# New SSM states summed by ScalarE and POOL, ten more weight pieces in three passes, constants later in the load order

## What was changed

The new states' sums leave VectorE: ScalarE copies each product from PSUM to SBUF (`copy_sums`), and POOL adds it to the decayed state (`new_states` on POOL). The ten pieces with u = 32 to 41 have all four blocks in three passes instead of three. The constants are loaded after the piece u = 4 instead of after u = 2, and ScalarE makes the high part of piece u = 4 in two halves, for which TensorE waits one by one. On VectorE the last convolution comes one slot earlier, `weighted_rows` one slot later (after the last gate's input), and the first half of the mixed activations' low part one slot earlier; the squares of y are written to `tok` instead of `xdt`.

```diff
 WARM = 12
+STATE_SUMS = ((0, 3), (2, 0))
...
-SPLIT_BLOCKS = [0, 0, 0, 2] + [4] * 13 + [3] * 4 + [4] * 6 + [3] * 15 + [4, 4, 3] * 7 + [4] * 12
+SPLIT_BLOCKS = [0, 0, 0, 2] + [4] * 13 + [3] * 4 + [4] * 6 + [3] * 5 + [4] * 10 + [4, 4, 3] * 7 + [4] * 12
 assert len(SPLIT_BLOCKS) == UNITS
...
 HI_COUNT = [sum(1 for v in SPLIT_UNITS if v <= u) for u in range(UNITS)]
+IN_HALVES = END["a1"] + 1
+HI_DONE = [HI_COUNT[u] + (u >= IN_HALVES) for u in range(UNITS)]
 FIFTH_HI = END["gate5"] + 4
...
             if SPLIT_BLOCKS[u]:
-                e.wait_ge(w_hi, HI_COUNT[u])
+                e.wait_ge(w_hi, HI_DONE[u])
                 cols = slice((UB - SPLIT_BLOCKS[u]) * BANK, UB * BANK)
...
                 load(x_pre_in[:, ks], ins["x_pre"][:, ks], f"x_pre_landed{h}")
-            unit(2)
+            for u in range(2, 5):
+                unit(u)
             load(consts[:, :], ins["consts"], "consts_landed")
-            for u in range(3, RAW):
+            for u in range(5, RAW):
                 unit(u)
...
+            def new_states(n):
+                h_old = (h_pre, h0)[n]
+                for g in range(2):
+                    hv = h_old[:, g * BANK:(g + 1) * BANK]
+                    pool.wait_ge(sem("h_decayed"), 2 * n + g + 1)
+                    pool.wait_ge(sem("h_summed"), 2 * n + g + 1)
+                    pool.tensor_tensor(hv, hv, tok[:, STATE_SUMS[n][g]], ALU.add).then_inc(sem("h_new"), 1)
+
             def gain_first_half():
...
             plan = {-2: [clear], 4: [hist_of_a], 5: [line_starts(0)], 6: [line_starts(1)], 9: [line_starts(2)],
-                    15: [seg_rhs], 16: [mask_c, mask_ws], 29: [lambda: decay_state(0)], 31: [lambda: decay_state(1)], 38: [line_f_starts], UNITS: [gain_first_half]}
+                    15: [seg_rhs], 16: [mask_c, mask_ws], 29: [lambda: decay_state(0)], 31: [lambda: decay_state(1)], 32: [lambda: new_states(0)], 33: [lambda: new_states(1)], 38: [line_f_starts], UNITS: [gain_first_half]}
             for u, n in TAPS_POOL.items():
...
                 cols = slice((UB - SPLIT_BLOCKS[u]) * BANK, UB * BANK)
-                act.activation(w_part(u, 0)[:, cols], raw(u)[:, cols], ACT.Copy).then_inc(w_hi, 1)
+                for cols in (slice(0, 2 * BANK), slice(2 * BANK, UB * BANK)) if u == IN_HALVES else (cols,):
+                    act.activation(w_part(u, 0)[:, cols], raw(u)[:, cols], ACT.Copy).then_inc(w_hi, 1)
...
                 move(outs["gmlp_v_s"], tok[NP_:R, 1], "stored_v")
+
+            def copy_sums(n):
+
+                for g in range(2):
+                    act.wait_ge(sem(("hp_sum", "hs_sum")[n]), g + 1)
+                    if n == 1 and g == 1:
+                        act.wait_ge(sem("h_new"), 1)
+                    act.activation(tok[:, STATE_SUMS[n][g]], (st, tr)[n][g], ACT.Copy).then_inc(sem("h_summed"), 1)
...
                 act.wait_ge(sem("y_diag"), 1)
-                act.activation(xdt, yv, ACT.Square, accum_out=stat(SS_Y, R)).then_inc(sem("y_sq"), 1)
+                act.activation(tok[0:R, 2:4].rearrange("p a n -> p (a n)"), yv, ACT.Square, accum_out=stat(SS_Y, R))\
+                    .then_inc(sem("y_sq"), 1)
...
                 24: [hi_gm], 26: [silu_c], 27: [lambda: gate(0, 4)],
-                30: [lambda: gate(4, 6), squares_y, root_y], 31: [hi_y], 37: [store_states, load_final_g],
+                30: [lambda: gate(4, 6), squares_y, root_y], 31: [hi_y], 32: [lambda: copy_sums(0)], 33: [lambda: copy_sums(1)], 37: [store_states, load_final_g],
                 END["ssm1"] - 1: [lambda: hi_mixed(0)], END["ssm1"] + 1: [lambda: hi_mixed(1)],
...
                 if first_split < UB:
-                    pe.wait_ge(w_hi, HI_COUNT[u])
+                    pe.wait_ge(w_hi, HI_DONE[u] - (u == IN_HALVES))
                 for wp, xp in PASSES:
...
                     for j, (name, k) in blocks[first_split:]:
+                        if u == IN_HALVES and (wp, xp) == PASSES[0] and j == UB // 2:
+                            pe.wait_ge(w_hi, HI_DONE[u])
                         if (wp, xp) == PASSES[0]:
...
                 pe.wait_ge(sem("mixed"), h + 1)
-                pe.wait_ge(sem("h_new"), 4)
+                pe.wait_ge(sem("h_summed"), 4)
                 turn(tr[h], gates[:, h * BANK:(h + 1) * BANK], R).then_inc(sem("mx_turned"), 1)
...
                     scaled(h, tr[h], "ssm_g", "y_turned", "y_hi", 8 + 4 * h, "y_scaled", "y_lo")
-
-            def new_states(n):
-                h_old, sums = ((h_pre, "hp_sum"), (h0, "hs_sum"))[n]
-                for g in range(2):
-                    hv = h_old[:, g * BANK:(g + 1) * BANK]
-                    dve.wait_ge(sem("h_decayed"), 2 * n + g + 1)
-                    dve.wait_ge(sem(sums), g + 1)
-                    dve.tensor_tensor(hv, hv, (st, tr)[n][g], ALU.add).then_inc(sem("h_new"), 1)
...
                 11: [lambda: [conv_x(i) for i in (8, 9)]], 12: [lambda: x_weighted(0), lambda: x_weighted(1)],
-                13: [lambda: x_weighted(2), lambda: x_weighted(3), lambda: conv_x(10)], 14: [lambda: conv_x(11)],
+                13: [lambda: x_weighted(2), lambda: x_weighted(3), lambda: conv_x(10), lambda: conv_x(11)],
                 17: [lambda: x_weighted(4), lambda: x_weighted(5)], 18: [norm_v], 19: [lambda: x_weighted(6), lambda: x_weighted(7)],
                 22: [gated_mix], 24: [norm_c], 25: [lambda: lo_of(by_block(pre[0], R), 0, "gm_hi", 1, "gm_lo")],
-                27: [lambda: lo_of(br_f[:, 4:8], 4, "c_hi", 1, "c_lo")], 28: [y_rows, weighted_rows], 31: [split_y],
-                32: [lambda: new_states(0)], 33: [lambda: new_states(1), rstd_s],
+                27: [lambda: lo_of(br_f[:, 4:8], 4, "c_hi", 1, "c_lo")], 28: [y_rows], 29: [weighted_rows], 31: [split_y],
+                33: [rstd_s],
             }
...
             s1, w1 = END["ssm1"], END["wo1"]
-            plan.setdefault(s1 - 1, []).insert(0, lambda: lo_of(by_block(tr[0], R), 0, "mx_hi", 1, "mx_lo"))
+            plan.setdefault(s1 - 2, []).insert(0, lambda: lo_of(by_block(tr[0], R), 0, "mx_hi", 1, "mx_lo"))
             plan.setdefault(s1 + 1, []).append(lambda: lo_of(by_block(tr[1], R), 4, "mx_hi", 2, "mx_lo"))
...
             plan.setdefault(w1 - 1, []).append(lambda: split_x2(1))
...
```

## The program it belongs to

```python
def layer(x, hist_a, h_ssm, hist_ssm, hist_ffn, lp):
    h = rmsnorm(x, norm1_g)
    proj = h @ w_in
    a1, a2, z, xbc, dt_raw, u, v = jnp.split(proj, [o1, o2, o3, o4, o5, o6], axis=-1)
    ga = a1 * jax.nn.sigmoid(a2)
    ca, new_hist_a = causal_dwconv(hist_a, ga, conf_conv_w, conf_conv_b)
    y_a = jax.nn.silu(layernorm(ca, conf_ln_g, conf_ln_b)) @ conf_w_out
    xbc_c, new_hist_ssm = causal_dwconv(hist_ssm, xbc, ssm_conv_w, ssm_conv_b)
    xs_, b_, c_ = jnp.split(jax.nn.silu(xbc_c), [...], axis=-1)
    y_ssd, new_h = ssd(xh, dt, a_neg, b_, c_, h_ssm)   # new_h = decay * h + sum of dt * x * B
    y_b = rmsnorm((y_ssd + ssm_d * xh) * jax.nn.silu(z), ssm_norm_g) @ ssm_w_out
    vn = layernorm(jax.nn.gelu(v), gmlp_ln_g, gmlp_ln_b)
    y_c = (jax.nn.gelu(u) * chunk_spatial(vn, gmlp_w_s, gmlp_b_s)) @ gmlp_w_out
    gates = jax.nn.sigmoid(h @ w_gate + b_gate).reshape(n, t, 3, D_MODEL)
    mixed = gates[:, :, 0] * y_a + gates[:, :, 1] * y_b + gates[:, :, 2] * y_c
    x = x + mixed @ w_o
    up = rmsnorm(x, norm2_g) @ ffn_w_up
    agc, new_hist_ffn = causal_dwconv(hist_ffn, up[..., :D_FF], ffn_conv_w, ffn_conv_b)
    x = x + (jax.nn.silu(agc) * up[..., D_FF:]) @ ffn_w_down
    return x, new_hist_a, new_h, new_hist_ssm, new_hist_ffn, vn
```

## Where the time went without the edit

| | us |
|---|---|
| median of 3 runs (334.65 to 336.03) | 335.3 |
| profiled execution, its own time | 334.67 |
| span of its slowest core | 332.8 |
| busy: TensorE matmul / VectorE / ScalarE / POOL | 320.8 / 271.2 / 225.4 / 62.5 |
| high parts (ScalarE L531) / low parts (VectorE L329), first group of each | 91.9 / 110.9 |

### Profiler output for the unedited kernel

One profiled execution on the slowest core, in us unless ns is written; L12 is line 12 of the kernel. 1 busy time (PEld: TensorE's weight loads), 2 busy tenths in 40 slices (PEclk: granted clock), 3 DMA queues, 4 the chain that ended last, 5 costly groups with the idle time before them and its releaser, 6 DMA issues.

```text
span 332.8 us, 4072 instructions; the slowest of 8 cores (329.3 to 332.8 us)
## 1 busy us (share of the span) xinstructions
PE 320.8 (96%) x1461; PEld 209.3 (63%) x1461; DVE 271.2 (81%) x332; ACT 225.4 (68%) x314; POOL 62.5 (19%) x91
## 2 busy tenths in 40 slices
PE   8998999999999999899999999999999999999993
PEld 6533798998998765456655544545565555556562
DVE  1538979998596968699996998997789989899861
ACT  1467529227535797797499566555998899899652
POOL 1000079859881000600001500000000000000010
PEclk9999999997999999999999999999999999999999
DMA  7999999108005299989999987899999999999801
GB/s 173 279 332 325 245 352 335 48 10 245 2 2 216 77 311 247 343 329 321 307 326 341 335 323 266 264 338 265 317 328 329 357 339 341 350 343 341 297 10 34
DMA packets 14788, 86.04 MB, mean 259 GB/s; under 512 B 2620, under 2 KB 2964, under 8 KB 5353
## 3 DMA queue, kind: packets, MB, share of 16 engines
q1 hardware_dynamic: 13188, 82.35, 75.2%
q10 hardware_dynamic: 1579, 3.43, 3.4%
HBM read 84.16 MB, written 1.61 MB: 258 GB/s over the span
## 4 chain that ended last, share of the span: by engine, by line
PE 53%; DMA 12%; ACT 11%; DVE 10%; issue 6%; SPq 6%; ACTq 0%; DVEq 0%
PE ps L1027 33%; DMA w_raw<-in_weights 12%; PE ps L1053 10%; ACT w_hi_part L531 5%; SPq L370 5%; DVE w_lo L329 3%; PE ps L1007 3%; PE ps L1049 2%; PE ps L1067 2%; SPq L382 1%; PE ps L1171 1%; DVE cscr L1445 1%; DVE gates L1629 1%; DVE gates L1623 1%; ACT gates L788 1%
## 5 line engine op out<-in xcount | busy, mean ns | idle before, releaser
L329 DVE TENSOR_TENSOR w_lo<-w_raw,w_hi_part 128x2048 fp32r<-128x2048 f32 (+2 forms) x53 | 110.9, 2108 | 17.4 <-ACT w_hi_part L531 17.1
L531 ACT ACTIVATE w_hi_part<-w_raw 128x2048 fp32r<-128x2048 f32 (+2 forms) x53 | 91.9, 1748 | 24.9 <-DMA w_raw<-in_weights 14.8
L1027 PE MATMUL ps<-w_hi_part,xs_main 128*70 128x512 f32 (+1 forms) x198 | 55.1, 419 | 2.0 <-ACT tok L636 2.0
L1027 PE MATMUL ps<-w_hi_part,br 128*70 128x512 f32 x184 | 53.9, 429 | 0.0
L1027 PEld LDWEIGHTS ps<-w_hi_part,xs_main 128*70 128x70 f32 (+1 forms) x198 | 30.4, 158 | 19.1 <-issue 4.2
L1053 PE MATMUL ps<-xs_pre,w_hi_part 128*128 128x390 f32 x160 | 41.7, 342 | 0.0
L1027 PEld LDWEIGHTS ps<-w_hi_part,br 128*70 128x70 f32 x184 | 25.1, 140 | 21.5 <-issue 8.6
L1053 PEld LDWEIGHTS ps<-xs_pre,w_hi_part 128*128 128x128 f32 x160 | 29.4, 189 | 0.3
L444 POOL TENSOR_SCALAR tap_product<-line_a,params 128x100 f32<-128x100 f32 (+2 forms) x31 | 28.1, 907 | 2.9
L1053 PE MATMUL ps<-xs_pre,w_lo 128*128 128x390 f32 x80 | 27.2, 340 | 0.0
L1027 PE MATMUL ps<-w_lo,xs_main 128*70 128x512 f32 (+1 forms) x92 | 26.2, 405 | 0.2 <-DVE w_lo L329 0.2
(11 more groups left out here) (261 smaller groups left out, 503.9 us busy)
## 6 DMA issues: line engine op xcount, KB each, us to landing
w_raw<-in_weights SPq DMA_DIRECT2D x61, 1024.0 KB, 15.1
more_raw<-in_weights SPq DMA_DIRECT2D x12, 1024.0 KB, 13.9
work<-in_x_pre SPq DMA_DIRECT2D x2, 780.0 KB, 13.1
w_raw<-in_weights SPq DMA_DIRECT2D x4, 256.0 KB, 6.2
w_raw<-in_weights SPq DMA_DIRECT2D x2, 512.0 KB, 10.4
gates<-in_b_gate ACTq DMA_DIRECT2D x1, 840.0 KB
rows<-in_rows SPq DMA_DIRECT2D x1, 536.0 KB, 25.2
h_pre<-in_x_main SPq DMA_DIRECT2D x2, 256.0 KB, 4.6
```

Of the source, the lines that this page charges most:

```text
L329: e.tensor_tensor(w_part(u, 1)[:, cols], raw(u)[:, cols], w_part(u, 0)[:, cols].bitcast(F32), ALU.subtract).then_inc(w_lo_done, 1)
L531: act.activation(w_part(u, 0)[:, cols], raw(u)[:, cols], ACT.Copy).then_inc(w_hi, 1)
L1027: mm = pe.matmul(acc[ACC[name]][0:lhs.shape[-1]], lhs, w_part(u, wp)[:, j * BANK:(j + 1) * BANK], start=(k == 0 and (wp, xp) == PASSES[0] ...
```

## Forecast, written ahead of the run

VectorE and TensorE were taken to run neck and neck from about 185 to 230 us, so a gain needed both shorter. VectorE's 1.6 less 0.5 and 0.6 gave 0.5 us, about no change: 335.8 us, range 332.3 to 338.2.

## Measured

Change in run time: +0.8%.

The changed kernel took 337.8 us, median of 5 runs (337.55 to 339.23), against 335.3 us before (5 runs, 334.16 to 336.03): a ratio of 1.008, 95% interval 1.0058 to 1.0102. It is slower by about 0.8%.

The account below looks back on a forecast made before the run.

Parts of the forecast that it names:

- VectorE sets the pace up to the second mixed half, and the extra low parts cost more than the state sums give back: VectorE before the second mixed half: nine low parts add 4.6 us, four state sums return 2.6, so 2.0 us more.
- The 1.7 us that ten cheaper blocks save TensorE: TensorE's ten pieces: three blocks in three passes cost 0.69 us each against 0.86 for a plain block, saving 1.7 us.
- VectorE's 0.4 us wait for ScalarE goes: VectorE's path before the second mixed half: its 0.4 us wait for ScalarE disappears, leaving 1.6 us of the added 2.0.
- Behind the second mixed half three shorter pieces on TensorE give back 0.5 us: After the second mixed half: three shorter TensorE pieces save 3 x 0.17 = 0.5 us.
- POOL's additions and the fuller ScalarE stretch VectorE's low parts: Strongest way to end slower: VectorE's stretched low parts stall TensorE at every late half, 338 us; chance of slower 0.28.
- The earlier start keeps 0.6 us: At the start: TensorE's 2.0 us wait for ScalarE's sigmoid shrinks as constants load later, with 0.6 us kept.

## Looking back

### Why the range held and the forecast of no change did not

The main cause of the loss is the fourth low part of the ten weight pieces (33 to 42), which VectorE has to make in the one stretch where it is already the engine that everything waits for. The stretch meant here and below runs from VectorE's first step on the SSM products, at about 182 us, to TensorE's last transpose of the residual, at about 230 us. With those pieces alone put back to three split blocks, the changed kernel took 332.4 to 333.8 us instead of 337.8, and the stretch fell from 51.3 to 45.1 us; before the change it was 45.7. With the ten pieces in three passes as the only edit to the kernel before, the time was 340.0 us.

The prediction said 335.8 us, about no change, with 332.3 to 338.2 as its range, and a chance of 0.28 for slower by over 0.5%. The range held 337.8; what came out was that less likely case, slower by 0.8%. Point by point (a mixed half is one of the two halves of the mixed activations, which VectorE sums and TensorE transposes):

- *VectorE sets the pace up to the second mixed half, and the extra low parts cost more than the state sums give back*: right, and well sized. Nine low parts ahead of the second mixed half at 2.28 instead of 1.75 us are 4.8 us (predicted 4.6); the sums gave back 2.4 us (predicted 2.6). The 1.7 us that ten cheaper blocks save TensorE bought nothing, since it waited: 2.7 us for the low part of y (the SSM output) and 1.4 us for a mixed half.
- *VectorE's 0.4 us wait for ScalarE goes*: wrong. ScalarE's high parts got longer too (the one waited for took 1.9 instead of 1.5 us), and the wait grew to 0.8 us.
- *Behind the second mixed half three shorter pieces on TensorE give back 0.5 us*: wrong. That part of the stretch grew by 0.8 us (from 10.4 to 11.2): VectorE set the pace there too. One more full low part lies there (two in a row took 4.49 us instead of 3.95), and TensorE waited 0.5 and 0.3 us for VectorE on core 1, where it had not waited before.
- *POOL's additions and the fuller ScalarE stretch VectorE's low parts*: given as the way to end slower, at 338 us, and left out of the sum. It happened: one low part took 3.27 instead of 2.29 us and three gated sums 0.2 to 0.4 us more each, together 1.75 us. It was not alone. At the 2.7 us wait TensorE's granted clock also fell, from full (2.4 GHz) to half (1.2 GHz), in seven of the eight cores: at half clock all through, four state products took 3.75 us instead of 1.9. With the wait cut to 0.3 us by the three split blocks, the clock stayed up through the stretch in all cores. POOL's additions and the fallen clock run side by side. With the wait filled by other matmuls, two cores kept their full clock over the whole stretch, and it still took 51.1 us; with POOL adding a single column the stretch still took over 51.2 us in the seven cores whose clock fell, and 49.4 us in the one whose clock did not. So either is enough for 1.7 to 2.0 us; that the stretch is shorter without both was seen in that one core.
- *The earlier start keeps 0.6 us*: right; TensorE's wait for ScalarE's sigmoid fell from 1.4 to 0.6 us, and its work from 40 us on began 0.5 us earlier, both in the mean of the cores.
- What the sum had no term for is the gain in the middle. VectorE's last convolution, one slot earlier, removed TensorE's 0.8 us wait for it and what hung on that: 1.5 us in the trace. As the only edit to the kernel before it gained 1.6 us by the ratio of the times and 2.3 by their medians (333.6 against 335.9 us). The prediction knew of the edit and did not price it.
- That the range held is in part luck. Against their predicted sizes the other terms came out 4.5 us to the slow side in all (low parts less sums 0.4, ScalarE 0.8, POOL or the clock 1.9, behind the second half 1.3, start 0.1), and this unpriced gain took 1.5 us of that back. Without it the time would have been, by an estimate from these numbers (337.8 + 1.5), 339.3 us, above the range.

The terms as measured are, in us: start -0.5, order -1.5, low parts less sums +2.4, ScalarE +0.4, POOL or the clock +1.9, behind the second half +0.8. That is +3.5; the end of the stretch moved by 3.6 in the mean of the cores, the spans by 3.2, the median by 2.5.

On POOL and VectorE the Trainium skill, "SBUF — State Buffer", section "Who interferes with whom", says that a VectorE instruction with two SBUF inputs contends with a GpSimd instruction that reads SBUF, and that one with at most one SBUF input (outside the two-port modes) does not. The trace agrees: the gated sum of two SBUF operands grew from 0.69 to 1.06 us while POOL added, and the product that takes one operand from PSUM stayed at 0.68. A low part that had begun before POOL's first addition was not stretched (2.29 us); there the addition took 2.91 us.

On the clock, the Trainium skill, "TensorE: Matmul & The Clock Gate", section "HAM oscillation — how this bites in real kernels", says that a wait between bursts of matmuls can drop the clock, so that the burst behind it starts slow. The trace agrees for six of the eight cores at once: a granted clock of 0.50 right behind the 2.7 us wait.

### What to carry to other kernels

A trade that takes work from the fuller engine and gives it more of another kind has to be summed on that engine, in the stretch where it sets the pace; what it saves on the engine that then waits is worth nothing. An operation moved to POOL was not free for VectorE here (1.75 us): look at which of VectorE's steps there read both operands from SBUF. Where two delays run side by side, taking one away shows nothing; it takes a core, or a run, in which both are gone.

### What the runs showed of the hardware that was not expected

The same wait of 2.7 us did not have the same effect on all cores. In the changed kernel's profiled execution the granted clock of six cores was at one half by 0.2 us after the wait's end and stayed there until some 7 us after its fall. In core 1 it fell 2.2 us after the wait's end, for 3.6 us. Core 7 kept its full clock behind this wait and lost it only at 213.4 us, for 3.8 us, behind a later wait of 1.75 us for a mixed half. The windows of core 0 and of core 7 (PEclk is the column ahead of the last two):

```profile
202.00:204.00 2.00, 2.00 (x5) 0.68 (x4) 2.00 (x2) 2.00 (x3) 2.00 (x1) 0.50 0.15 61
204.00:206.00 2.00, 2.00 (x6) 1.13 (x5) 1.93 (x3) 1.63 (x4) 2.00 (x2) 0.50 0.00 0
```

```profile
202.00:204.00 2.00, 2.00 (x8) 0.98 (x7) 1.90 (x1) 2.00 (x3) 1.38 (x1) 1.00 0.70 287
204.00:206.00 2.00, 2.00 (x10) 1.25 (x9) 1.97 (x3) 1.62 (x3) 2.00 (x2) 1.00 0.03 12
```

What decides it is left open. POOL, too, paid for the overlap: its four additions of 128 x 512 took 9.7 us (4.62 + 5.07), while the two products of the same size by which it decays the second state ran in 2.04 us together (those of the first state in 3.56).
